# Latent attention in a two-layer decoder trunk: values with swapped operands, one transposed output per head, and a gate that is scaled by GpSimd and turned beside the probabilities

## What was changed

The values become the stationary operand and the probabilities the moving one: four matmuls a head, 512, 384, 256 and 128 columns wide, in place of ten of 128 columns, and the output stands transposed in PSUM (value columns by queries). The turned probabilities of a whole head are kept for that (`probT`, two heads). `turn_o` is gone. The factor 1/sum lies along the queries and can't be a scalar of a partition any more, so GpSimd multiplies silu(z) with it (`scale_z`, two tiles at a time), TensorE turns the scaled z in the bank of the turned probabilities, ScalarE copies it out (`z_out`), and VectorE multiplies it with the output once a head. GpSimd makes the k factors for two tiles at once, and its rotation takes four instructions in place of six (left out below). The values and the z of the last head come behind the first 12 products of the output projection. The order of GpSimd's work behind the slots is unchanged.

```diff
@@ -216,13 +216,20 @@
...
-prob = place("prob", 95 * KB, [P, 2, SEQ])
-probT = place("probT", 99 * KB, [P, 2, SEQ])
...
+prob = place("prob", 34 * KB, [P, 2, SEQ])
+ROW = SEQ - P
+probT = [place(f"probT{a}", (95 - 22 * a) * KB, [P, (NT + 1) * ROW]) for a in range(2)]
+zT = place("zT", 81 * KB, [P, SEQ])
+prob_tiles = lambda h, i: probT[h % 2][:, i * P:i * P + (i + 1) * ROW].rearrange(
+    "p (j c) -> p j c", c=ROW)[:, :, 0:P]
+pt_tiles = lambda i: pt_bank[:, 0:(i + 1) * P].rearrange("p (j c) -> p j c", c=P)
+z_head = lambda h: z_sb[:, :, h * DV0:(h + 1) * DV0]
+by_tile = lambda ap: ap.rearrange("p (t c) -> p t c", t=NT)
@@ -1223,24 +1231,35 @@
...
-        i = s % NT
-        pe.wait_ge(exp_done, s + 1)
+        h, i = s // NT, s % NT
+        if s < SLOTS0:
+            pe.wait_ge(exp_done, s + 1)
         if s:
             pe.wait_ge(pt_ready, s)
-        for j in range(i + 1):
-            last = nc.tensor.transpose(pt_bank[:, j * P:(j + 1) * P],
-                                       prob[:, i % 2, j * P:(j + 1) * P], ident[:, :])
+        if h and i in (1, 2):
+            pe.wait_ge(zt_ready, 2 * (h - 1) + i)
+        if s < SLOTS0:
+            for j in range(i + 1):
+                last = nc.tensor.transpose(pt_bank[:, j * P:(j + 1) * P],
+                                           prob[:, i % 2, j * P:(j + 1) * P], ident[:, :])
+        if h and i < 2:
+            tiles = range(NT) if s == SLOTS0 else range(2 * i, 2 * i + 2)
+            pe.wait_ge(z_scaled, 2 * h if s == SLOTS0 else 2 * (h - 1) + i + 1)
+            for t in tiles:
+                at = t * P if s == SLOTS0 else (i + 1 + t % 2) * P
+                last = nc.tensor.transpose(pt_bank[:, at:at + P], z_head(h - 1)[:, t, :], ident[:, :])
         last.then_inc(t_done, 1)
-    def values(s):
-        h, i = s // NT, s % NT
-        if s == 0:
+    def values(h):
+
+        if h == 0:
             pe.wait_ge(kv_out, 2 * NT)
-        pe.wait_ge(pt_ready, s + 1)
-        pe.wait_ge(o_free, s + 1)
-        for j in range(i + 1):
-            last = nc.tensor.matmul(o_bank[:, 0:DV0], probT[:, i % 2, j * P:(j + 1) * P],
-                                    kv_sb[:, h % 4 * NT + j, NOPE:WKV], start=j == 0, stop=j == i)
+        pe.wait_ge(pt_ready, NT * h + NT)
+        pe.wait_ge(o_free, h + 1)
+        for j in range(NT):
+            last = nc.tensor.matmul(o_bank[:, j * P:SEQ], kv_sb[:, h % 4 * NT + j, NOPE:WKV],
+                                    probT[h % 2][:, j * ROW + j * P:j * ROW + SEQ],
+                                    start=j == 0, stop=j == NT - 1)
         last.then_inc(pv_done, 1)
@@ -1250,27 +1269,12 @@
...
             project_kv(k_tile(s))
-        if s >= SLOTS0 - 2:
-            turn_o(s - SLOTS0 + 2)
-        if 2 <= s:
-            values(s - 2)
+        if s % NT == 1 and NT < s < SLOTS0:
+            values((s - 1) // NT - 1)
         if 1 <= s <= SLOTS0:
...
-
-    def turn_o(k):
-
-        if k == 0:
-            pe.wait_ge(q_scaled, H // 2 * NT)
-            pe.wait_ge(kv_out, SLOTS0)
-        if k >= 4:
-            pe.wait_ge(o_lo_made, k - 3)
-        pe.wait_ge(o_free, 4 * k + 5)
-        for t in range(NT):
-            last = nc.tensor.transpose(bank[4 + k % 4][:, t * P:(t + 1) * P],
-                                       z_sb[:, t, k * P:(k + 1) * P], ident[:, :])
-        last.then_inc(o_turned, 1)
@@ -1290,19 +1294,29 @@
...
     def out_products():
-        for g in range(OUT_J):
+        pe.wait_ge(m_lo, 1)
+        pe.wait_ge(max_done, SLOTS0)
+        for t in range(NT):
+            if t == 1:
+                turn_probs(SLOTS0)
+                values(H - 1)
+            if t == 2:
+                pe.wait_ge(zt_ready, 2 * H)
+            if t == NT - 1:
+                pe.wait_ge(o_free, H + 1)
+            for k in range(KP):
+                if t == 0:
+                    pe.wait_ge(o_lo_made, k + 1)
+                last = mid_product(0, t, k, o_hi, o_lo)
+            last.then_inc(m_done, 1)
+        for g in range(1, OUT_J):
             pe.wait_ge(m_lo, g + 1)
             for k in range(KP):
-                kt = g * KP + k
-                pe.wait_ge(o_lo_made, kt + 1)
+                pe.wait_ge(o_lo_made, g * KP + k + 1)
                 for t in range(NT):
-                    if kt == 0 and t == NT - 1:
-                        pe.wait_ge(o_free, 4 * H + 1)
                     last = mid_product(g, t, k, o_hi, o_lo)
...
                         last.then_inc(m_done, 1)
-                if kt + 4 < ZZ // P:
-                    turn_o(kt + 4)
         for g in range(OUT_J, OUT_PIECES):
@@ -1623,8 +1637,19 @@
...
         i = s % NT
-        nc.scalar.activation(probT[:, i % 2, 0:(i + 1) * P], pt_bank[:, 0:(i + 1) * P],
-                             ACT.Copy).then_inc(pt_ready, 1)
+        nc.scalar.activation(prob_tiles(s // NT, i), pt_tiles(i), ACT.Copy).then_inc(pt_ready, 1)
+
+    def z_out(s):
+
+        h, i = s // NT - 1, s % NT
+        act.wait_ge(t_done, s + 1)
+        if i == 0:
+            act.wait_ge(o_free, h + 1)
+        if s == SLOTS0:
+            nc.scalar.activation(zT[:, :], pt_bank[:, :], ACT.Copy).then_inc(zt_ready, 2)
+        else:
+            nc.scalar.activation(zT[:, 2 * i * P:2 * (i + 1) * P], pt_bank[:, (i + 1) * P:(i + 3) * P],
+                                 ACT.Copy).then_inc(zt_ready, 1)
@@ -1639,6 +1664,8 @@
...
             probs_out(s - 1)
+        if s % NT in (1, 2) and NT < s < SLOTS0:
+            z_out(s - 1)
         if 0 <= s < SLOTS0:
@@ -1652,7 +1679,10 @@
...
         if s >= SLOTS0 - 1:
-            o_high(s - SLOTS0 + 1)
+            o_high(2 * (s - SLOTS0 + 1))
+            o_high(2 * (s - SLOTS0 + 1) + 1)
+        if s == SLOTS0 + 1:
+            z_out(SLOTS0)
@@ -1666,8 +1696,10 @@
...
     def o_high(k):
-        act.wait_ge(o_turned, k + 1)
-        nc.scalar.activation(o_hi[:, k, :], bank[4 + k % 4][:, :], ACT.Copy).then_inc(o_hi_made, 1)
+        if k == 9:
+            act.wait_ge(pv_done, H)
+        act.wait_ge(o_free, k + 2 if k < 13 else H + 1)
+        nc.scalar.activation(by_tile(o_hi[:, k, :]), z_head(k), ACT.Copy).then_inc(o_hi_made, 1)
@@ -1895,39 +1927,49 @@
...
-    def k_factor(m):
+    def k_factors_of(m):
         t = m % NT
-        pool.wait_ge(k_squares, m + 1)
-        at = ms_k[:, t:t + 1]
-        o.link(nc.gpsimd.tensor_scalar(at, at, ms_c[:, t, 0:1], kpe_ms[:, t, 1:2], ALU.mult, ALU.add))
-        nc.gpsimd.tensor_tensor(at, at, minus_half[:, 0:1], ALU.pow).then_inc(k_factors, 1)
-        pool.wait_ge(k_factors, m + 1)
-        nc.gpsimd.tensor_tensor(kn[:, m % QRING, 0:2 * ROPE].rearrange("p (c d) -> p c d", c=2),
-                                kpe_sb[:, t:t + 1, :].to_broadcast([P, 2, ROPE]),
-                                at.unsqueeze(1).to_broadcast([P, 2, ROPE]), ALU.mult).then_inc(k_rotated, 1)
+        pool.wait_ge(k_squares, m + 2)
+        at = ms_k[:, t:t + 2]
+        o.link(nc.gpsimd.tensor_tensor(at, at, ms_c[:, t:t + 2, 0], ALU.mult))
+        o.link(nc.gpsimd.tensor_tensor(at, at, kpe_ms[:, t:t + 2, 1], ALU.add))
+        nc.gpsimd.tensor_tensor(at, at, minus_half[:, 0:2], ALU.pow).then_inc(k_factors, 1)
+        pool.wait_ge(k_factors, m // 2 + 1)
+        nc.gpsimd.tensor_tensor(kn[:, m % QRING:m % QRING + 2, 0:2 * ROPE].rearrange("p m (c d) -> p m c d", c=2),
+                                kpe_sb[:, t:t + 2, :].unsqueeze(2).to_broadcast([P, 2, 2, ROPE]),
+                                at.unsqueeze(2).unsqueeze(2).to_broadcast([P, 2, 2, ROPE]),
+                                ALU.mult).then_inc(k_rotated, 1)
...
+    def scale_z(h, i):
+
+        pool.wait_ge(sum_turned, NT * h + 2 * i + 2)
+        at = z_head(h)[:, 2 * i:2 * i + 2, :]
+        r = rinv[:, h % 2, 2 * i:2 * i + 2].unsqueeze(2).to_broadcast([P, 2, DV0])
+        nc.gpsimd.tensor_tensor(at, at, r, ALU.mult).then_inc(z_scaled, 1)
+
     def step(s):
-        if k_tile(s) is not None:
-            k_factor(k_tile(s))
+        if s >= NT and s % NT < 2:
+            scale_z(s // NT - 1, s % NT)
+        if k_tile(s) is not None and s % 2:
+            k_factors_of(k_tile(s - 1))
         if (q_tile(s - 1) or 0) >= NT - 1:
@@ -2234,22 +2276,28 @@
...
         dve.wait_ge(t_done, s + 1)
-        nc.vector.tensor_copy(probT[:, i % 2, 0:(i + 1) * P],
-                              pt_bank[:, 0:(i + 1) * P]).then_inc(pt_ready, 1)
-
-    def gate(s):
+        nc.vector.tensor_copy(prob_tiles(s // NT, i), pt_tiles(i)).then_inc(pt_ready, 1)
+
+    def turn_sum(s):
...
         dve.wait_ge(exp_done, s + 1)
-        o.link(nc.vector.reciprocal(rinv[:, i:i + 1], rowsum[:, h % 2, i:i + 1]))
-        dve.wait_ge(pv_done, s + 1)
-        at = z_sb[:, i, h * DV0:(h + 1) * DV0]
-        nc.vector.scalar_tensor_tensor(at, o_bank[:, 0:DV0], rinv[:, i:i + 1], at, ALU.mult,
-                                       ALU.mult).then_inc(o_free, 1)
```

(65 more changed lines are left out.)

## What the kernel has to compute

```python
def mla_mixer(h, pos, w_in, g_cq, w_uq, g_ckv, w_ukv, g_q, g_k, w_out):
    c_q, c_kv, k_pe, z = jnp.split(h @ w_in, ...)
    q = (rms_norm(c_q, g_cq) @ w_uq).reshape(B, S, MLA_HEADS, MLA_QK)
    kv = (rms_norm(c_kv, g_ckv) @ w_ukv).reshape(B, S, MLA_HEADS, MLA_NOPE + MLA_V)
    k_nope, v = kv[..., :MLA_NOPE], kv[..., MLA_NOPE:]
    k = jnp.concatenate([broadcast(k_pe), k_nope], axis=-1)
    q = rope(rms_norm(q, g_q), pos, MLA_ROPE)
    k = rope(rms_norm(k, g_k), pos, MLA_ROPE)
    # causal, in query blocks of 128; p = softmax(q k^T * scale); o = p v
    o = causal_block_attention(q, k, v, MLA_QK ** -0.5)
    o = o.reshape(B, S, MLA_HEADS * MLA_V) * jax.nn.silu(z)
    return o @ w_out
```

## Baseline

| what | value |
|---|---|
| median of 3 runs | 880.86 us |
| the profiled execution's own time | 881.28 us |
| its span | 879.5 us |
| TensorE busy (matmul) | 859.3 us, 98% |
| TensorE weight loads | 733.8 us, 83% |
| VectorE busy | 560.6 us, 64% |
| GpSimd busy | 511.6 us, 58% |
| ScalarE busy | 496.7 us, 56% |
| share of the chain that ended last: TensorE / VectorE / ScalarE | 85% / 8% / 3% |

### One profiled run, no edit

How to read it: one execution, slowest core, us unless ns; L and a number is a source line. 1 busy time by engine, 2 the same in 40 slices (tenths; PEclk the granted TensorE clock), 3 DMA queues, 4 the chain that set the end, 5 groups by cost and what they waited for, 6 DMA issues and landing times.

```text
span 879.5 us, 17986 instructions
## 1 busy us (share of the span) xinstructions
PE 859.3 (98%) x6553; PEld 733.8 (83%) x6553; DVE 560.6 (64%) x1652; ACT 496.7 (56%) x1120; POOL 511.6 (58%) x717
## 2 busy tenths in 40 slices
PE   6999998999999999999999999999999999999998
PEld 6999998899998988888888888778877677777786
DVE  5899987888898888412111113477699678788521
ACT  5456666887788877432233223444443888878620
POOL 2000418888988886243347443565684799888631
PEclk9999999999999999999999999999999999999999
DMA  6432323011110110212238212123321100100011
GB/s 213 130 97 97 101 74 100 14 52 52 40 53 14 52 28 35 97 48 96 94 95 171 93 49 94 50 95 103 96 82 62 50 1 3 50 3 2 2 48 48
DMA packets 39329, 59.01 MB, mean 67 GB/s; under 512 B 8757, under 2 KB 22346, under 8 KB 39242
## 3 DMA queue, kind: packets, MB, share of 16 engines
q1 hardware_dynamic: 39200, 57.85, 21.0%
q10 hardware_dynamic: 42, 0.01, 0.0%
HBM read 55.63 MB, written 2.10 MB: 66 GB/s over the span
## 4 chain that ended last, share of the span: by engine, by line
PE 85%; DVE 8%; ACT 3%; issue 2%; POOL 1%; DMA 0%; ACTq 0%; DVEq 0%; POOLq 0%
PE bank L97 19%; PE bank L99 18%; PE bank L98 18%; PE bank L1242 4%; PE bank L579 2%; PE bank L578 2%; DVE w_lo L2097 2%; PE bank L472 2%; PE bank L490 2%; PE bank L499 2%; PE bank L491 2%; PE bank L1231 2%; PE bank L1203 1%; PE bank L1204 1%; DVE w_raw L2113 1%
## 5 line engine op out<-in xcount | busy, mean ns | idle before, releaser
L1943 POOL TENSOR_TENSOR w_lo<-w_raw,w_hi 128x2048 fp32r<-128x2048 f32 (+1 forms) x26 | 118.2, 4548 | 147.2 <-ACT w_hi L1665 147.1
L97 PE MATMUL bank<-w_hi,h_hi 128*128 128x512 f32 (+3 forms) x472 | 171.2, 363 | 1.8 <-DVE h_lo L2017 1.0
L99 PE MATMUL bank<-w_hi,h_lo 128*128 128x512 f32 (+3 forms) x472 | 166.5, 353 | 0.0
L98 PE MATMUL bank<-w_lo,h_hi 128*128 128x512 f32 (+3 forms) x472 | 166.5, 353 | 0.0
L97 PEld LDWEIGHTS bank<-w_hi,h_hi 128*128 128x128 f32 x472 | 88.8, 188 | 15.0 <-issue 3.2
L775 POOL TENSOR_TENSOR p<-kvr,p 128x512 f16<-128x512 f32 (+1 forms) x96 | 88.2, 940 | 18.8 <-ACT p L693 18.7
L99 PEld LDWEIGHTS bank<-w_hi,h_lo 128*128 128x128 f32 x472 | 88.7, 188 | 11.5
L98 PEld LDWEIGHTS bank<-w_lo,h_hi 128*128 128x128 f32 x472 | 88.9, 188 | 10.0
L1665 ACT ACTIVATE w_hi<-w_raw 128x2048 fp32r<-128x2048 f32 (+1 forms) x26 | 49.1, 1890 | 76.7 <-PE bank L99 76.7
L97 PE MATMUL bank<-w_hi,o_hi 128*128 128x512 f32 x192 | 77.6, 404 | 0.0
L97 PE MATMUL bank<-w_hi,c_hi 128*128 128x256 f32 (+1 forms) x224 | 76.3, 341 | 1.1 <-DVE qn L2183 1.1
(11 more groups left out here) (359 smaller groups left out, 2437.6 us busy)
## 6 DMA issues: line engine op xcount, KB each, us to landing
w_raw<-in_nsa_w_in SPq DMA_DIRECT2D x10, 1024.0 KB, 5.1
w_raw<-in_mla_w_in SPq DMA_DIRECT2D x8, 1024.0 KB, 5.2
w_raw<-in_mla_w_out SPq DMA_DIRECT2D x8, 1024.0 KB, 5.0
w_raw<-in_nsa_w_in SPq DMA_DIRECT2D x8, 984.0 KB, 5.1
w_raw<-in_nsa_w_out SPq DMA_DIRECT2D x4, 1024.0 KB, 5.2
w_raw<-in_mla_w_uq SPq DMA_DIRECT2D x7, 576.0 KB, 4.1
w_raw<-in_mla_w_ukv SPq DMA_DIRECT2D x15, 256.0 KB, 2.7
w_raw<-in_mla_w_in SPq DMA_DIRECT2D x4, 704.0 KB, 5.7
```

Of the source, the lines that this page charges most:

```text
L97: nc.tensor.matmul(out, a[0], b[0], start=start, stop=False)
L98: nc.tensor.matmul(out, a[0], b[1], start=False, stop=False)
L99: return nc.tensor.matmul(out, a[1], b[0], start=False, stop=stop)
L1943: nc.gpsimd.tensor_tensor(w_lo[g % 2][:, :, 0:width], w_raw[g % 2][:, :, 0:width], w_hi[g % 2][:, :, 0:width].bitcast(F32), ALU.subtract). ...
```

## Measured

The kernel now needs 1.2% more time.

The changed kernel takes 891.96 us, the median of 5 runs (888.93 to 893.75), beside 881.23 us (880.55 to 881.72) for the kernel before: a ratio of 1.0121 with a 95% interval of 1.0107 to 1.0134. It is 10.7 us slower. The kernel before has five runs here, the three above and two more.

The account below looks back on a forecast made before the run. TensorE was taken to bound the kernel in the slots, never idle from 160 to 340 us. The terms +5.1 - 1.6 - 1.4 - 1.0 gave +1.1 us, so 882.0 us, between 876 and 887 us.

Parts of the forecast that it names:

- new idle time at the end of the slots: Before the output projection: products can't start within 5.6 us of the last exponential, TensorE has 0.5 us to do; 5.1 us idle.
- fewer records of the values: Values in the slots: records fall from 20 to 8 a head, streamed columns stay; gains 0.1 us a head, 1.6 us.
- turns that leave the projection: Twelve groups leave the output projection, at 0.57 us each, for slots at 0.11 us a transpose: 1.4 us less.
- old waits that go: At 351 to 361 us: some 1 of the 2.5 us of waits goes against the new idle time.
- The side: Whole kernel: slower by over 0.2%, chance 0.42; within 0.2% 0.30; faster by over 0.2% 0.28.
- The way to the other side: Values in the slots: wide float32 records stream faster or gaps close, 0.5 us a head; then 874 us.
- VectorE's work to be off the path: VectorE has some 10% to spare in the slots; the work it loses was off the path; no size given.

## Afterwards

### Why the prediction was wrong

The forecast was 882.0 us (876 to 887 us), most likely a little slower: 5.1 us of new idle time at the end of the slots, less 1.6 us by fewer records of the values, 1.4 us by turns that leave the projection and 1.0 us by old waits that go, 1.1 us more in all. Measured: 891.96 us beside 881.23 us, 10.7 us more. The side was right, the size and the range were not.

**The main cause.** The first products of the output projection need two things, GpSimd's low part of the weights and VectorE's low parts of the attention output. The change put both late and made them exclude each other. GpSimd reaches its part only after scaling the last head's z, so it was ready at 374.0 us in place of 352.9 us, and TensorE stood idle for 6.3 us. VectorE's subtraction now reads both operands from SBUF, and stands still while GpSimd subtracts: 5.01 us for an instruction of 0.67 us. With GpSimd's part early alone the kernel took 891.4 us, no clear gain: the products began 6.5 us earlier, but then stopped 3.5 us for VectorE, and a lower clock behind that took most of the rest. With that and GpSimd's second part held back until four low parts of the output were made, it took 885.3 us, 4.5 us above the kernel before in place of 10.7 us. In the profiles some 1.3 us of that gain came from the clock, in a stretch ahead of both waits. With the values of head 14 also moved out of the last head's softmax it took 883.0 us, 2.1 us above the kernel before. So these three together are 8.6 of the 10.7 us; their single shares depend on each other (moving the values gave 2.3 us here, and 4.9 us with the subtractions still colliding), and the last 2 us stay open.

**The values: right in kind, gain half as large.** It was forecast that the swap leaves the streaming time as it is and gains 0.1 us a head. A head's values took 2.20 us before and 2.15 us after, with 8 records in place of 20: 0.05 us a head, 0.8 us in place of 1.6 us. The way to the other side, that wide records stream faster, did not come.

**The turns: their gain was misread.** The forecast took 0.57 us for a group of four turns in the projection, the distance from its first weight load to the next product's, and so 1.4 us as gained by moving twelve groups into the slots at 0.11 us a turn. TensorE's own rows of before give less:

```profile
400.63 0.40 PE L99 MATMUL bank<-w_hi,o_lo 128*128 128x512 f32 x1
400.87 0.60 PE L1271 MATMUL bank<-ident,z_sb 128*128 128x128 f32 x4
401.22 0.48 PE L97 MATMUL bank<-w_hi,o_hi 128*128 128x512 f32 x1
401.54 0.39 PE L98 MATMUL bank<-w_lo,o_hi 128*128 128x512 f32 x1
```

Two products stand 0.91 us apart here and 0.46 us apart without turns between them, so a group costs 0.45 us, the same as four turns in a slot. The gain was nothing. The trace agrees: from the first output product on the kernel before needed 517.0 us; 5.4 us of turns left, and 2.6 us came in (values and z of the last head), which gives 514.2 us. The changed kernel needed 515.7 us, and 1.5 us is what the lower clock cost the first products (six stood 0.43 us apart in place of 0.23 us, the first two 0.59 us in place of 0.32 us).

**The idle time at the end of the slots: the mechanism was right, its size was not.** This is the step that failed. It said that the last exponential, the scaling of z and GpSimd's low part would stand in a chain in front of the first product, 5.6 us long, with 5.1 us of idle time, and that 1.0 us of old waits would go. The chain was there, but from the last exponential to the first product it took 374.08 - 366.19 = 7.9 us. VectorE's reciprocal is not due 0.2 us after the exponential: it came behind a copy, a gate, another reciprocal and a low part of the output, 1.7 us later. The scaling took 0.98 us, for which the forecast had an estimate of 0.9 us from no row. GpSimd's part took 4.99 us in place of 4.54 us, as VectorE's subtraction had started first. And the sum was laid onto the exponential of the old trace, at 359.2 us; the new one ended at 366.2 us. Of these 7.0 us, 3.6 had gathered before the last projection. Most of the rest comes from the wide values of head 14: they stand in one block between two softmax steps of the last head, where the short ones of before filled gaps slot by slot, and took 3.79 us at the lower clock. With this block moved, and nothing else, the last exponential ended 2.3 us earlier. In sum, from the last projection of the slots to the first output product it took 30.4 us in place of 22.4 us, 8.0 us more, although 2.6 us of TensorE's work had left that stretch; the forecast had 5.1 - 1.0 = 4.1 us for it. By an estimate from these numbers that is about 6 of the 9.6 us that the forecast lacked; the gains of values and turns are 2.2 us, and the lower clock in the projection 1.5 us.

**The operand that moved from PSUM to SBUF: not seen.** The forecast took VectorE's work to be off the path. By the profile of before it was: 0.69 us, also in the middle of a GpSimd subtraction, with one operand in PSUM. The diff shows the source going from `bank` to `z_head(k)`, and nothing was made of it. The Trainium skill, "SBUF — State Buffer", section "Who interferes with whom", says that a VectorE instruction with two SBUF inputs contends with a GpSimd instruction that reads SBUF, and that the later one blocks until the other is done. The traces agree, with 5.01 us for one such instruction beside GpSimd, 0.67 us apart from it, and 0.69 us with a PSUM operand. That the operand's place makes the difference is read from these rows; no run put it back in PSUM. The kernel before shows the same on a small scale, with an instruction that has two SBUF operands (median of its 64 records: 0.35 us):

```profile
241.46 0.54 POOL L1924 TENSOR_TENSOR qn<-rotq 128x128 f32<-128x128 f32 x1
```
```profile
241.53 0.62 DVE L2208 SCALAR_TENSOR_TENSOR kn<-kv_sb,ms_k,gk 128x128 f32<-128x128 f32 x1
```

**The clock: not counted.** The forecast priced all work at the full clock. The granted clock fell to its lower level, 0.50, after stretches in which TensorE had waited: six records of the first products stood 0.43 us apart in place of 0.23 us, and the eight records of the values of head 14 took 3.79 us in place of 2.32 us. By these rows that is 1.2 us and 1.5 us, some 2.7 us in all.

**The range.** Its upper end of 887 us left the idle time 5 us to grow. An idle stretch of an engine that bounds the kernel is a chain of other engines' steps, each in a queue, and here every step that was off was off to the long side.

### What to carry to other kernels

When a change puts work ahead of something that used to be ready long in advance, follow that thing to its consumer: the new wait is the end of the chain in the new schedule, with the queues of every engine on it, and not an instruction time added to an old timestamp. Where a consumer waits for two producers, removing one wait shows only the second; open both before judging either (0.6 us for the first alone, some 6 us for both). And look at the operands that change their memory: a VectorE subtraction that went from one SBUF operand to two took as long as the GpSimd instruction beside it. Last, look at the clock stretch by stretch before a difference of 1 or 2 us is put down to an edit: some 1.3 us of one gain above came from a stretch that the edit could not reach.

### What the runs showed of the hardware

A VectorE subtraction of 512 columns with both operands in SBUF took 5.01 us where it met a GpSimd subtraction of 4.5 us, and 0.67 us where it did not; with one operand in PSUM it took 0.69 us inside such a GpSimd instruction. It was not slowed in proportion but held: it ended 0.56 us after GpSimd's. Where VectorE's started 0.06 us ahead, GpSimd's took 4.99 us in place of 4.54 us. The plain float32 matmul here streams its columns at nearly the same price whether they come in records of 128 or of up to 512: 1,280 columns, each in two records, took 2.20 us in 20 records and 2.15 us in 8. The granted clock fell to its lower level in a stretch with waits of only 1.26 and 0.67 us and little work between them, not just in the wait of 6.3 us; in the run with GpSimd's low part early and its second part held back the clock kept 1.00 from 355 to 360 us, behind the same two waits, and the fall came at 365 us. What decides between the two was not tested.
